# Two transformer blocks on one core: norms split from PSUM, another order of weights in the first block, and two fp32 projections as three split products

### What does this kernel compute?

```python
# first block
ada = c @ w_ada + b_ada                      # 1024 -> 6144, six vectors of 1024
shift1, scale1, gate1, shift2, scale2, gate2 = split(ada, 6)
h = rms_norm(x, g_norm1) * (1 + scale1) + shift1
z = h @ w_in                                 # q, k, v, index q/k/weights, pool, two gates
y_attn = dsa_attention(q, k, zv, iq, ik, ziw) @ w_up_attn    # relu(iq.ik)*iw, top-64 keys, softmax
y_pool = pool_mixer(zp, w_pool_grp, s_pool) @ w_up_pool
mixed = (sigmoid(zg_a) * y_attn + sigmoid(zg_p) * y_pool) @ w_out
x = x + gate1 * mixed
h2 = rms_norm(x, g_norm2) * (1 + scale2) + shift2
x = x + gate2 * peer_ffn(h2, w_peer_q, subkeys, u, v)        # 16384 experts, 8 heads x top 16
# second block
h = rms_norm_2(x, norm1_g)
rx, rgate, q, kc, vc, ks, vs, kw, vw, nsa_g, mg_rnn, mg_attn = split(h @ w_in_2)
y_rnn = (rg_lru(causal_dwconv(rx)) * gelu(rgate)) @ w_rnn_out
o = nsa(q, kc, vc, ks, vs, kw, vw, nsa_g)    # compressed, selected and window attention, gated
y_attn = o @ w_attn_out
x = x + (sigmoid(mg_rnn) * y_rnn + sigmoid(mg_attn) * y_attn) @ w_out_2
gate, val = split(causal_dwconv(rms_norm_2(x, norm2_g) @ w_up))
x = x + (gelu(gate) * val) @ w_down
```

### What does the change do?

Norms: the sum of squares runs by half rows, as each becomes ready; one token tile is scaled by ScalarE, the other by VectorE; the high part is written by ScalarE and the low part by VectorE straight from the transposed PSUM bank (where there is a shift, over one VectorE copy), two feature chunks at a time, and the next projection waits pair by pair. First block: four adaLN blocks leave the input projection's stretch of the stream; `up_pool` runs before the first attention; `ada8` is multiplied by TensorE; `ada9` goes with `up_attn`, `ada4` and `ada5` with the output projection, `ada10` and `ada11` with the query projection; GpSimd multiplies no adaLN block. Attention output (`ao`) and mixing projection (`oo`) of the second block become split products; their inputs are split from PSUM. Smaller parts: ReLU of the index products on ScalarE; the 48 gate columns of the second block are computed feature-major with the last recurrent blocks; its squares move between projections; the position bias of the compression is a further group of columns of the main products; the last quarters of the expert values and of the down projection go bank by bank; the result is stored in four pieces.

```diff
-ADA_DVE = 10
+PAIRED = {"in2": "ada6", "in4": "ada7", "up_attn": "ada9", "out0": "ada4", "out1": "ada5", "pq0": "ada10",
+          "pq1": "ada11"}
     order = [f"ada{j}" for j in range(4)]
-    for i in range(Z1B):
-        order += [f"in{i}"] + [f"ada{j}" for j in [i + 3] if 4 <= j < ADA_DVE]
-    order += [f"ada{j}" for j in range(ADA_DVE, ADA_B)]
-    order += ["up_attn", "up_pool", "out0", "out1", "pq0", "pq1"]
+    for name in [f"in{i}" for i in range(Z1B)] + ["up_pool", "ada8", "up_attn", "out0", "out1", "pq0", "pq1"]:
+        order += [name] + [PAIRED[n] for n in [name] if n in PAIRED]
-SPLIT = [... in ("in", "pq", "u", "v", "r", "z", "ro", "fg", "fv",
+SPLIT = [... in ("in", "pq", "u", "v", "r", "z", "ro", "ao", "oo", "fg", "fv",
...
# TensorE
+            pe.wait_ge(sem("pool_kept"), 4)
+            up_pool(0, 1)
             transposes("qk1", N1, "qk1_normed", 1)
+            up_pool(2)
...
+            up_pool(3)
+            pe.wait_ge(sem("y_pool_kept"), 4)
+            ada(6)
+            ada(7)
+            ada_products(8)
+            pe.wait_ge(sem("scored"), T)
             attention("a1")
             token_major("up_attn", OT1, lambda t, o: 2 * t + o, per=1, inner=D)
-            token_major("up_pool", poolT, lambda t, o: 4 + 2 * t + o, per=1, inner=D)
-            pe.wait_ge(sem("m1_ready"), 1)
-            for j in range(4, ADA_B):
...
-                ada(j)
+            wait_used(pe, "ada9")
+            ada(9)
             transposes("m1", M1, "m1_ready", 1)
...
+            token_major("out0", MT1, lambda t, o: 4 + 2 * t)
+            out1(0, 1, 2)
+            for j in (4, 5):
+                wait_used(pe, f"ada{j}")
+                ada(j)
+            out1(3)
...
+            pe.wait_ge(sem("scores_kept"), 8)
+            for j in (10, 11):
+                wait_used(pe, f"ada{j}")
+                ada(j)
...
-            pe.wait_ge(sem("attn2_kept"), 4)
+            pe.wait_ge(sem("attn2_split"), 4)
             for half in range(2):
-                token_major(f"ao{half}", OT2, lambda t, o, half=half: 2 * t + half)
+                token_major(f"ao{half}", hT, lambda t, o, half=half: 2 * t + half)
             transposes("m2", M2, "m2_ready", 4)
-            pe.wait_ge(sem("turned_kept"), kept_by("m2", KC))
             for half in range(2):
-                token_major(f"oo{half}", MT2, lambda t, o, half=half: 4 + 2 * t + half)
-            transposes("n4", XN4, "n4_scaled", T)
-            pe.wait_ge(sem("n4_split"), 2)
+                token_major(f"oo{half}", hT, lambda t, o, half=half: 4 + 2 * t + half, mixed=(half == 0))
+            transposes("n4", XN4, "norm_scaled", nth_norm("n4", T, T))
...
# compression: products of the position columns
-                for l in ls:
-                    last = pe.matmul(PS[:, 2 + kv, 0:1], w[:, l % (CLEN // 4), :],
-                                     col("pek" if kv == 0 else "pev", l), start=(l == 0), stop=(l == CLEN // 2 - 1))
...
# ScalarE
+            def split_high(tag, scale=None):
+                for c in range(0, KC, 2):
+                    if scale:
+                        act.wait_ge(sem("turned"), turned_by(tag, c // 2 + 1))
+                        act.activation(hTh[:, c, :], PS[:, c // 2, 0:S], ACT.Identity, scale=scale(c))
+                        ins = act.activation(hTh[:, c + 1, :], PS[:, c // 2, S:2 * S], ACT.Identity, scale=scale(c + 1))
+                    else:
+                        act.wait_ge(sem("norm_shifted"), nth_norm(tag, KC // 2, c // 2 + 1))
+                        ins = act.activation(hTh[:, c:c + 2, :], normed1[:, c:c + 2, :], ACT.Copy)
+                    ins.then_inc(sem("norm_high"), 1)
...
+            squares(0, 0, 1024, 2)
+            z2(3)
+            z2(4)
+            squares(1024, KS2, 256, 4)
+            squares(1280, KW2, 256, 5)
...
# VectorE
-            def split_input(tag, src):
-                for i, c in enumerate((slice(0, KC // 2), slice(KC // 2, KC))):
-                    dve.wait_ge(sem("turned_kept"), kept_by(tag, KC))
-                    link(dve.tensor_copy(hTh[:, c, :], src[:, c, :]))
-                    dve.tensor_tensor(hTl[:, c, :], src[:, c, :], hTh[:, c, :].bitcast(F32),
-                                      ALU.subtract).then_inc(sem(f"{tag}_split"), 1)
+            def split_low(tag, scale, shift=None):
...
+                for c in range(0, KC, 2):
+                    if shift and c + 2 < KC:
+                        shifted(c + 2)
+                    dve.wait_ge(sem("norm_high"), nth_norm(tag, KC // 2, c // 2 + 1))
...
+                            ins = dve.scalar_tensor_tensor(hTl[:, i, :], PS[:, c // 2, (i - c) * S:(i - c + 1) * S],
+                                                           scale(i), high_[:, i - c, :], ALU.mult, ALU.subtract)
+                    ins.then_inc(sem("norm_split"), 1)
```

More of the change, by code:

```diff
@@ L351, in turned_by, with nth_norm, r_bank, ffn_bank @@
             return KC // 2 * TURNS.index(tag) + n
+        KEPT = {"qk1": KC, "m1": KC, "q2": KC, "k2": KC, "c2": 2 * KC, "pz": KC}
         def kept_by(tag, n):
-            i = TURNS.index(tag)
-            return KC * (i + (i > TURNS.index("c2"))) + n
+            return sum(KEPT.get(other, 0) for other in TURNS[:TURNS.index(tag)]) + n
+        NORMS = ("n1", "n2", "n3", "n4")
+        HALVES = {"n1": ((0, 0), (0, 1), (1, 0), (1, 1)), "n2": ((0, 0), (1, 0), (0, 1), (1, 1)),
+                  "n3": ((0, 0), (0, 1), (1, 0), (1, 1)), "n4": ((0, 0), (1, 0), (0, 1), (1, 1))}
+        def nth_norm(tag, each, n):
+            return each * NORMS.index(tag) + n
         normed1 = Z[:, 0, 0:KC * S].rearrange("p (c s) -> p c s", c=KC)
-        normed2 = RX.rearrange("p b s -> p (b s)")[:, 0:KC * S].rearrange("p (c s) -> p c s", c=KC)
+        def r_bank(i):
+            return 4 + i if i < 4 else i % 4
+        def ffn_bank(f):
+            return 4 * ((f + 1) % 2)
         def ada_acc(j):
@@ L427, in _ @@
                 sp_.dma_start(ring[:, b % RING, :], quarter_ap(b)).then_inc(loaded[b % RING], 16)
-            sp_.wait_ge(sem("result_ready"), 4)
-            sp_.dma_start(out.rearrange("(t p) d -> p t d", p=P), X[:, :, :]).then_inc(sem("x_moved"), 16)
-            sp_.wait_ge(sem("x_moved"), 16)
+            for t in range(T):
+                for half in range(2):
+                    sp_.wait_ge(sem("result_ready"), 2 * t + half + 1)
+                    cs = slice(half * NB, (half + 1) * NB)
+                    sp_.dma_start(out[t * P:(t + 1) * P, cs], X[:, t, cs]).then_inc(sem("x_moved"), 16)
+            sp_.wait_ge(sem("x_moved"), 16 * 4)
         SMALL_ALL, LATER_ALL = 16 * 4, 16 * 5
@@ L459, in ada, with ada_products, wait_quarter, token_major @@
                 last.then_inc(sem("ada_summed"), 1)
[L461 to L468, removed]
+            def ada_products(j):
+                for q in range(QUARTERS):
+                    wait_loaded(pe, f"ada{j}", q)
+                    w = slot(f"ada{j}", q)
+                    for k in range(4):
+                        for c in range(2):
+                            last = pe.matmul(PS[:, 7, 4 * j + k:4 * j + k + 1], w[:, c, k * P:(k + 1) * P],
+                                             col("cT", 2 * q + c), start=(q == k == c == 0),
+                                             stop=(q == QUARTERS - 1 and c == 1), skip_group_check=True)
+                    free_slot(f"ada{j}", q, last)
+            def wait_quarter(name, q):
+                if SPLIT[quarter_no(name, q)]:
+                    wait_split(pe, quarter_no(name, q))
+                else:
+                    wait_loaded(pe, name, q)
+            def token_major(name, src, bank, per=2, rows=P, first=True, last=True, inner=NB, c0=0, norm=None,
+                            bank_done=None, quarters=range(QUARTERS), mixed=False):
+                for h in quarters[:-2] if bank_done else quarters:
+                    wait_quarter(name, h)
+                    if norm:
+                        pe.wait_ge(sem("norm_split"), nth_norm(norm, KC // 2, (per * h + per + 1) // 2))
+                    if mixed:
+                        pe.wait_ge(sem("mixed_split"), h + 1)
                     w = slot(name, h, inner)
@@ L478, in token_major, with feature_major @@
                     free_slot(name, h, ins)
-            def feature_major(name, q, width, place):
+                if not bank_done:
+                    return
+                pair = (QUARTERS - 2, QUARTERS - 1)
+                for h in pair:
+                    wait_quarter(name, h)
+                outs = [(t, o) for t in range(T) for o in range(inner // NB)]
+                for t, o in outs:
+                    for h in pair:
+                        for i in range(per):
+                            c = c0 + per * h + i
+                            ins = product(pe, PS[:, bank(t, o), :], src[0:rows, c, t * P:(t + 1) * P],
```

(109 more changed lines are left out.)

312 lines of the change are left out of this document (167 added, 145 removed).

### Where does the old version spend its time?

One profiled execution on the slowest core, in us unless ns is written; L12 is line 12 of the kernel. 1 busy time (PEld: TensorE's weight loads), 2 busy tenths in 40 slices (PEclk: granted clock), 3 DMA queues, 4 the chain that ended last, 5 costly groups with the idle time before them and its releaser, 6 DMA issues.

```text
span 1863.3 us, 27808 instructions
## 1 busy us (share of the span) xinstructions
PE 1649.7 (89%) x10051; PEld 1421.6 (76%) x10051; DVE 1164.4 (62%) x1676; ACT 834.7 (45%) x1413; POOL 1150.3 (62%) x482
## 2 busy tenths in 40 slices
PE   2676587799999999999999997799979989869998
PEld 2555334799999999978888886799868855469986
DVE  6677612299957777778888886645434274158760
ACT  1334201455557666645554443366544443044442
POOL 0657401489996666678888885656854700058886
PEclk9999678899999999999999999798988999989999
DMA  7575123255454434345555554344432501335553
GB/s 259 213 249 196 58 89 124 91 181 175 171 183 145 140 137 147 137 154 193 193 191 191 192 192 141 125 162 155 161 133 102 181 23 46 124 125 182 186 185 126
DMA packets 78967, 286.95 MB, mean 154 GB/s; under 512 B 8737, under 2 KB 9249, under 8 KB 78754
## 3 DMA queue, kind: packets, MB, share of 16 engines
q1 hardware_dynamic: 78160, 283.51, 43.8%
q10 hardware_dynamic: 722, 2.27, 0.3%
HBM read 284.70 MB, written 1.05 MB: 153 GB/s over the span
## 4 chain that ended last, share of the span: by engine, by line
PE 77%; DVE 11%; POOL 3%; ACT 3%; DMA 3%; issue 2%; ACTq 0%; SPq 0%; DVEq 0%; POOLq 0%
PE PS L341 21%; PE PS L342 20%; PE PS L343 20%; PE PS L339 6%; POOL low L1730 3%; DMA ring<-in_stream 2%; DVE region L1299 2%; PE PS L663 2%; PE PS L662 1%; PE PS L443 1%; DVE hTl L1206 1%; DVE hTh L1205 1%; PE PS L710 1%; ACT region L892 1%; PE PS L506 1%
## 5 line engine op out<-in xcount | busy, mean ns | idle before, releaser
L1730 POOL TENSOR_TENSOR low<-ring,high 128x1024 fp32r<-128x1024 f32 x448 | 1108.5, 2484 | 695.9 <-ACT high L844 695.4
L844 ACT ACTIVATE high<-ring 128x1024 fp32r<-128x1024 f32 x448 | 471.8, 1058 | 509.1 <-PE PS L343 414.9
L341 PE MATMUL PS<-hTh,high 128*128 128x256 f32 (+1 forms) x1728 | 495.9, 287 | 32.8 <-DVE hTl L1206 28.2
L342 PE MATMUL PS<-hTl,high 128*128 128x256 f32 (+1 forms) x1728 | 491.9, 285 | 0.0
L343 PE MATMUL PS<-hTh,low 128*128 128x256 f32 (+1 forms) x1728 | 491.4, 284 | 0.0
L341 PE MATMUL PS<-high,hTh 128*128 128x512 f32 (+1 forms) x928 | 365.7, 394 | 34.2 <-POOL low L1730 19.2
L342 PE MATMUL PS<-low,hTh 128*128 128x512 f32 (+1 forms) x928 | 362.1, 390 | 0.0
L343 PE MATMUL PS<-high,hTl 128*128 128x512 f32 (+1 forms) x928 | 361.8, 390 | 0.0
L341 PEld LDWEIGHTS PS<-hTh,high 128*128 128x128 f32 (+1 forms) x1728 | 324.4, 188 | 34.9 <-DVE hTl L1206 29.3
L1514 DVE TENSOR_TENSOR hTl<-region,hTh 128x256 fp32r<-128x256 f32 x128 | 289.2, 2260 | 56.5 <-ACT hTh L1027 56.5
L342 PEld LDWEIGHTS PS<-hTl,high 128*128 128x128 f32 (+1 forms) x1728 | 324.4, 188 | 0.1
(11 more groups left out here) (275 smaller groups left out, 1719.9 us busy)
## 6 DMA issues: line engine op xcount, KB each, us to landing
ring<-in_stream SPq DMA_DIRECT2D x536, 512.0 KB, 3.2
X<-in_x SPq DMA_DIRECT2D x1, 1024.0 KB, 5.0
region<-in_band ACTq DMA_DIRECT2D x1, 1024.0 KB
result<-X SPq DMA_DIRECT2D x1, 1024.0 KB, 4.0
region<-in_skeys ACTq DMA_DIRECT2D x1, 512.0 KB
region<-in_consts ACTq DMA_DIRECT2D x1, 352.0 KB, 2.9
region<-in_wpool ACTq DMA_DIRECT2D x1, 256.0 KB
cols<-in_cols SPq DMA_DIRECT2D x1, 228.0 KB, 5.1
```

The costliest lines, as they stand in the source:

```text
L341: pe.matmul(out_, sh, mh, start=start, stop=False, **kw)
L342: pe.matmul(out_, sh, ml, start=False, stop=False, **kw)
L844: act.activation(high[:, b % RING, :], ring[:, b % RING, :], ACT.Copy).then_inc(rounded[b % RING], 1)
L1730: pool.tensor_tensor(low[:, b % RING, :], ring[:, b % RING, :], high[:, b % RING, :].bitcast(F32), ALU.subtract).then_inc(left[b % RING], 1)
```

### How fast was the old version?

| | |
|---|---|
| median of 3 runs | 1860.54 us (1855.5 to 1861.64) |
| profiled execution, own time | 1865.07 us |
| its span in the profile | 1863.3 us |
| mean granted TensorE clock | 0.944 |
| busy: TensorE, weight load | 1649.7 us (89%), 1421.6 us (76%) |
| busy: VectorE, ScalarE, GpSimd | 1164.4 us (62%), 834.7 us (45%), 1150.3 us (62%) |
| DMA | 286.95 MB, mean 154 GB/s |
| chain that ended last | PE 77%, DVE 11%, POOL 3%, ACT 3%, DMA 3%, issue 2% |

### Faster or slower?

Change in run time: -5.8%.

The kernel after takes 1753.76 us (median of 3, 1746.9 to 1754.73) against 1860.54 us: a ratio of 0.9422, 95% interval 0.9377 to 0.9468, 106.8 us less. The profiled execution spans 1752.0 us (1863.3 before), and the mean granted clock is 0.963 (0.944). The forecast was 1755 us.

The account below looks back on a forecast made before the run. TensorE bounds most of the span, and the change acts where it waits for another engine, the weight stream or its own slow small products. Terms sum to -113 us, 1748; with some left for new waits, 1755 us, range 1722 to 1792.

Parts of the forecast that it names:

- The input projection falls from 108 to 85 us: First block, input projection: nine weight blocks of 2.1 MB instead of thirteen stream at 244 GB/s, -23 us.
- The pool projection into the wait for the index choice: First block: the pool projection, half the size of the output projection, moves into the index choice's wait, -14 us.
- the adaLN sums out of the way: First block: the adaLN sums fill most of a 22.8 us half-clock stretch, about 8 stay, -15 us.
- The output and query projections pay 15 us: First block: moved adaLN blocks make both projections stream 8.4 MB each, 34 us at 244 GB/s, +15 us.
- The slower case: Mixed stages stream at 124 GB/s, both projections' splits wait for ring round trips: +105 us, 1870 us; chance slower 0.04.
- The norms give 33 us: Four norms: waits of 39.0 us for the last input split shrink to about 3 each, other work overlaps, -33 us.
- The squares move under a projection: Second block: the squares move under a projection and take away the 13.0 us wait, -12 us.
- The gate columns give 7 us: Second block: the narrow gate products, -7 us.
- One-column products of the compression -10: Second block, compression: the one-column products, 3.32 us per 16, go, -10 us.
- fp32 projections -9 with the attention's split: Second block: two fp32 projections become split products, 22 us for 27.75 each, -11 us; splitting the attention's output, +2.
- ends of stages -5: Pipelined ends of stages, -5 us.
- The four terms of the first block's order: First block: input projection -23 us, pool projection -14, adaLN sums -15, moved adaLN blocks in output and query projections +15.

### Why was the prediction right in the total and wrong in parts?

The main cause of the 106.8 us is that TensorE no longer waits where it waited, in a sum of parts and not in one: in the profiled executions, 111 us apart, its idle time fell from 213.6 to 136.5 us, its busy time by 34. Put back one at a time, with the rest left as in the new kernel: the norms' handover +30.5 us, the small parts (position columns of the compression, ends bank by bank, store in pieces) +19.1, the first block's order +14.1, the two projections in fp32 +10.6, the gate columns +5.5. That is 79.8. Of the other 27, about 21 lie in two stretches where one part seems to hide another; this is read from stage lengths, as no run puts two parts back together. From the recurrent blocks to the queries' transposes the old kernel took 203.0 us and the new one 184.4, but with the gate columns alone put back it takes 191.7: 11.3 of the 18.6 remain, most of them (9.5) in the stage of the wait for the normed queries. From output projection to experts the second norm's handover is worth 12.1 us under the old load (81.9 to 69.7) and 1.9 under the new (94.2 to 92.3): 10.2 that neither part alone brings back. A further 2.7 stands in the index stage, which with the old order of weights put back, and the ReLU left on ScalarE, took 57.2 us against 59.9. The last 3 us are not assigned.

The steps of the prediction:

- *The input projection falls from 108 to 85 us because nine blocks go through the stream and not thirteen.* Right: its products took 85.4 us (86.7 to the first product behind them), and with the old order back 108.2 to there.
- *The pool projection into the wait for the index choice, and the adaLN sums out of the way: -14 and -15.* Right where the time leaves (up projection to output projection 59.5 to 25.3 us, -34). The step that failed is that the wait was taken as free: the index stage grew by 10.8 us. `ada8`, a block of adaLN weights, is now multiplied by TensorE there in one-column products at half clock (0.50), 14 us that end 7.7 us after VectorE has chosen the keys; with 21 of the 32 left out the attention began 8.4 us earlier and the kernel took 1743.4 us.
- *The output and query projections pay 15 us for the adaLN blocks they now stream.* Right in mechanism, too small in size. Against the old kernel the two stages grew by 5.1 and 11.7 us, but their norm became cheaper too; with the old order of weights alone put back they were 9.8 and 12.8 us shorter, so the load costs 22.6. The stream ran at 197 and 191 GB/s, under the 244 that the forecast took. The slower case, a stream at 124 GB/s, did not come; its +105 us on the sum of 1748 also make 1853 us, and not the 1870 stated.
- *The norms give 33 us, four waits of 39.0 us shrinking to about 3 each.* The total is right (30.5 with the norms put back), in part by luck. The waits fell further (to 0.9 us for the first two norms together, and none is left for the other two), but TensorE's waits for GpSimd's split of the weights are 24.8 us with the new norms and 12.7 with the old. The four norms are not alike: the third and fourth give 8.5 and 13.0 us, the first and second 2.4 and 1.9. The first now waits 7.8 us for GpSimd to split the first weights, since ScalarE rounds them only after the norm's high parts, and the second is followed by a stage that the stream holds up.
- *The squares move under a projection and take away the 13.0 us wait for the normed queries: -12.* This step failed. The squares moved, and the wait is 10.6 us. Its releaser is VectorE, whose other work the prediction did not price: VectorE is busy 79.5 of 80.4 us there, against 25.3 before, because its operations take 1.2 us alone and 3.3 us beside a subtraction of GpSimd, and GpSimd is now busy 73.6 of the 80.4 us, against 60.2 of 80.7. With the gate columns as narrow products again, VectorE is busy 27.4 us there and the wait is 2.9 us, so the squares' move does pay where VectorE is not held up. The Trainium skill, "SBUF — State Buffer", section "Who interferes with whom", says that a VectorE instruction with two inputs in SBUF contends with a GpSimd instruction that reads SBUF, and that the later of the two blocks until the other is done. The trace agrees: in the run with the narrow products an operation of 3.32 us begins 0.6 us into a subtraction of 2.8, about what is left of that and then 1.2.
- *The gate columns give 7 us.* The stage got 18.3 us shorter, because the narrow products had also run in a stretch at a clock of 0.63, but part of it is given back at the wait for the normed queries: with the narrow products put back the stage was 16.5 us longer and the next one 9.2 shorter. In all the kernel was 5.5 us slower with them, which is not clear of the spread. The 7 came near by the balance of two things that the prediction had not seen, which is luck.
- *One-column products of the compression -10, fp32 projections -9 with the attention's split, ends of stages -5.* Right in direction and near in size: 13.1, 10.6, and 2.8 and 3.7 us. Within the 10.6 one term was too small: the two projections gave 11.3 as forecast, but the attention ahead of them became 6.1 us longer and not 2, and about 6 us came from the transposes between them, the fourth norm and the feed-forward, which had no term.

So the total of 1755 came out in part by luck: two terms that were missing or failed (about +11 at the index choice, +12 at the queries) met others that were too small, the stage of the gate columns (18 for 7), the up projections (34 for 29) and the compression (13 for 10), and about 7 us left for new waits. The four terms of the first block's order show it best: they come to -37 us in the forecast, and the old order alone put back costs 14.1: of the 56 us that the new order saves in two stages, 36 are paid back in three, at the index choice (13.4) and in the stages with the moved load (22.6). The mean granted clock does not order these kernels: with the old order in the first block it was 0.968, above the 0.963 of the faster kernel. Within a stretch it counts, as in the compression, 0.60 with the one-column products and 0.98 without.

### What carries over to other kernels?

Work moved into an engine's wait is free only up to the moment the wait ends: compare its length, at the clock of that stretch, with the time from there to the releaser. Before a wait is booked as gained, read what its releaser does in the whole stretch, and whether a faster consumer makes another engine run beside it. Parts that serve the same stretch are not additive: put back one at a time they showed 80 of 107 us.

### What did the runs show of the hardware?

VectorE's `scalar_tensor_tensor` and `tensor_tensor` on 84x1024 took 1.19 and 1.22 us with GpSimd idle (in the run with the narrow gate products), 3.32 and 3.31 with GpSimd subtracting; a scan of 84x256 took 0.61 and 2.76 us (four in 2.43 and 11.04), about one subtraction of GpSimd (20.26 us for 7) each.

With the one-column products of the compression put back, TensorE was busy there without a pause, 23.11 of 23.11 us with products of 60 and of 1 column, at a mean granted clock of 0.60, between the levels of 2.4 and 1.2 GHz; with products of 75 columns alone the stage ran at 0.98 and 64 of them took 8.53 us.
